# Low parts of six output weight halves a layer made by a GpSimd DMA that adds

### Which function is being tuned?

```python
merged = ga * (oa @ P['proj_a'][l]) + gb * (ob @ P['proj_b'][l]) + gc * (oc @ P['proj_c'][l])
return merged @ P['w_out'][l], ...      # w_out: 1024 x 1024
x = x + rmsnorm(m, P['mix_post_g'][l])
```

### What was edited?

For the six output halves 28 to 33 of each layer, ScalarE writes the rounded high part as before and then the same rounding negated into the room of the low part. A GpSimd DMA adds the half still in `raw` onto it. VectorE's six subtractions are dropped. TensorE and the reload of `raw` wait for the landing of the DMA, with a semaphore for each half.

```diff
+H_ADDED = H_OUT + 2
...
+        def wait_added(eng, l, h):
+            eng.wait_ge(low_added[h - H_ADDED], l * 16 + 16)
+        def wait_low(eng, l, h):
+            if h >= H_ADDED:
+                wait_added(eng, l, h)
+            else:
+                eng.wait_ge(S["half_lo"], l * H_ADDED + (h + 1))
...
                 elif j < B_B + 2 or j >= B_PROJ + 2:
-                    sp.wait_ge(S["half_lo"], l * NHALF + (last_half(j - 2) + 1))
+                    h = last_half(j - 2)
+                    if h > H_ADDED:
+                        wait_added(sp, l, h - 1)
+                    wait_low(sp, l, h)
...
+                for h in range(H_ADDED, NHALF):      # GpSimd, at the end of a layer
+                    pool.wait_ge(S["half_neg"], l * 6 + (h - H_ADDED + 1))
+                    pool.dma_start(split_half(h)[1], full_half(h), accum_op=ALU.add).then_inc(low_added[h - H_ADDED], 16)
...
                 for h in range(H_OUT + 2, NHALF):    # TensorE
                     j, c = half_block(h)
-                    pe.wait_ge(S["half_lo"], l * NHALF + (h + 1))
+                    wait_low(pe, l, h)
...
-                fn(split_half(h)[0], full_half(h), ACT.Copy).then_inc(S["half_hi"], 1)
+                m = fn(split_half(h)[0], full_half(h), ACT.Copy)
+                if h < H_ADDED:
+                    m.then_inc(S["half_hi"], 1)
+                else:
+                    fn(split_half(h)[1], full_half(h), ACT.Copy, scale=-1.0).then_inc(S["half_neg"], 1)
...
-                low_half(l, H_OUT + 2)
-                low_half(l, H_OUT + 3)
-                for h in range(H_OUT + 4, NHALF):
-                    low_half(l, h)
-                    if h == NHALF - 2:
-                        add_squares(l, 3, 0)
-                for j in (1, 2):
+                for j in range(3):
                     add_squares(l, 3, j)
```

More of the change, by code:

```diff
@@ L297, in trunk @@
         names = """ones_loaded const_loaded lg_loaded prm_loaded prm_ready sw_loaded shift_loaded lru_loaded ss_loaded hs_loaded
-        block_done full_done half_done half_hi half_lo branch_hi branch_lo merged_hi merged_lo x_new sq_ready sq_added sq_last first_done hi_ready lo_ready uh_ready sum_done rt_ready u_ready u_full silu_ready h_ready
+        block_done full_done half_done half_hi half_lo half_neg branch_hi branch_lo merged_hi merged_lo x_new sq_ready sq_added sq_last first_done hi_ready lo_ready uh_ready sum_done rt_ready u_ready u_full silu_ready h_ready
         lgexp_in lgexp_out zero_ready eps_ready pa_ready pbc_ready lora_in_ready lora_act_ready lora_done lora_ready
@@ L312, in trunk @@
         w_loaded = [sem("w_loaded0"), sem("w_loaded1")]
+        low_added = [sem(f"low_added{i}") for i in range(NHALF - H_ADDED)]
         pair_free = [sem("pair_free0"), sem("pair_free1")]
@@ L1265, in low_half @@
                 hi, lo_ = split_half(h)
-                dve.wait_ge(S["half_hi"], l * NHALF + (h + 1))
+                dve.wait_ge(S["half_hi"], l * H_ADDED + (h + 1))
                 if h == H_PROJ + 1:
```

### Where does the old version spend its time?

The page is one execution under the profiler, slowest core; times in us unless marked ns, Lnnn a source line. Parts: engine busy times, 40 slices in busy tenths (PEclk is TensorE's granted clock), DMA queues, the critical chain, the costliest instruction groups (busy, mean ns, idle before and its releaser), DMA issues.

```text
span 2144.8 us, 30974 instructions
## 1 busy us (share of the span) xinstructions
PE 2095.9 (98%) x12624; PEld 1850.4 (86%) x12624; DVE 1320.5 (62%) x1975; ACT 816.9 (38%) x932; POOL 39.2 (2%) x74
## 2 busy tenths in 40 slices
PE   7999999999999999999999999999999999999998
PEld 6999997777766699999999999877777667999998
DVE  4564586776556776555375645766765576766644
ACT  5554451212142245554354535412112422455542
POOL 1000000000000000000000000000000000000000
PEclk9999999999999999999999999999999999999999
DMA  5434431111133243444433443311111323434442
GB/s 210 155 142 155 156 118 46 51 52 68 45 110 121 91 159 117 157 150 146 171 144 144 149 160 136 105 42 60 58 50 65 121 90 130 158 117 142 152 157 103
DMA packets 38067, 252.13 MB, mean 118 GB/s; under 512 B 4720, under 2 KB 4912, under 8 KB 9424
## 3 DMA queue, kind: packets, MB, share of 16 engines
q1 hardware_dynamic: 33120, 234.60, 30.6%
q0 software_dynamic: 4848, 16.13, 2.1%
HBM read 242.05 MB, written 8.67 MB: 117 GB/s over the span
## 4 chain that ended last, share of the span: by engine, by line
PE 86%; DVE 7%; ACT 2%; DVEq 2%; issue 1%; DMA 1%; SPq 0%; ACTq 0%
PE dps L581 43%; PE dps L534 15%; PE dps L489 10%; DVE tmp L1218 2%; PE mx L679 2%; PE mx L673 2%; PE mx L681 2%; ACT tmp L895 1%; PE mx L551 1%; DMA raw<-in_wstream 1%; PE mx L789 1%; PE mx L799 1%; DVEq L1668 1%; PE mx L489 1%; PE mx L822 1%
## 5 line engine op out<-in xcount | busy, mean ns | idle before, releaser
L534 PE MATMUL dps<-u,raw 128*128 128x320 f32 x1536 | 474.8, 441 | 0.0
L581 PE MATMUL dps<-uh,whi 128*128 128x320 f32 x1408 | 430.5, 306 | 16.2 <-DVE wlo L1215 15.3
L1215 DVE TENSOR_TENSOR wlo<-raw,whi 128x2048 fp32r<-128x2048 f32 x136 | 311.8, 2292 | 214.8 <-ACT whi L895 209.7
L581 PE MATMUL dps<-uh,wlo 128*128 128x320 f32 x1408 | 434.3, 308 | 0.0
L581 PE MATMUL dps<-ul,whi 128*128 128x320 f32 x1408 | 432.9, 307 | 0.0
L895 ACT ACTIVATE whi<-raw 128x2048 fp32r<-128x2048 f32 x138 | 262.9, 1905 | 381.5 <-PE dps L581 371.4
L534 PEld LDWEIGHTS dps<-u,raw 128*128 128x128 f32 x1536 | 274.1, 192 | 89.2 <-issue 10.0
L581 PEld LDWEIGHTS dps<-uh,whi 128*128 128x128 f32 x1408 | 264.9, 188 | 20.1 <-issue 17.8
L581 PEld LDWEIGHTS dps<-uh,wlo 128*128 128x128 f32 x1408 | 264.9, 188 | 0.0
L581 PEld LDWEIGHTS dps<-ul,whi 128*128 128x128 f32 x1408 | 264.0, 187 | 0.6
L581 PE MATMUL dps<-hfh,whi 128*128 128x320 f32 x704 | 218.4, 310 | 0.0
(11 more groups left out here) (302 smaller groups left out, 3019.9 us busy)
## 6 DMA issues: line engine op xcount, KB each, us to landing
raw<-in_wstream SPq DMA_DIRECT2D x220, 1024.0 KB, 4.8
hs<-in_st_hgrn POOLq DMA_DIRECT2D x8, 512.0 KB, 3.7
out_o_hgrn<-hs POOLq DMA_DIRECT2D x8, 512.0 KB, 3.0
sw<-in_smallw POOLq DMA_DIRECT2D x2, 1024.0 KB, 6.5
ss<-in_st_rwkv POOLq DMA_DIRECT2D x8, 256.0 KB, 3.9
out_o_rwkv<-ss POOLq DMA_DIRECT2D x8, 256.0 KB, 2.3
x<-in_xT SPq DMA_DIRECT2D x4, 320.0 KB, 4.0
out_yT<-x SPq DMA_DIRECT2D x4, 320.0 KB, 2.2
```

The lines of the kernel that those rows point to most:

```text
L534: m = pe.matmul(dps[:, 2 * s + c, 0:T], w[:, k, c * P:(c + 1) * P], u[:, k, :], start=k == 0, stop=k == KD - 1, skip_group_check=True)
L581: m = pe.matmul(dps[:, 2 * half + c, 0:T], w[:, k, c * P:(c + 1) * P], v[:, k0 + k, :], start=first and k == 0 and i == 0, stop=last and k ...
L1215: return nc.vector.tensor_tensor(out, a, b, op)
```

### How fast was the old version?

| | us |
|---|---|
| median of 3 runs (2146.47 to 2147.2) | 2146.8 |
| profiled execution, its own time | 2146.61 |
| its span | 2144.8 |
| PE busy | 2095.9 (98%) |
| DVE busy | 1320.5 (62%) |
| ACT busy | 816.9 (38%) |
| POOL busy | 39.2 (2%) |
| software queue (GpSimd's transfers) | 4848 packets, 16.13 MB |

### Faster or slower?

The kernel now needs 1.2% more time.

| | before | after |
|---|---|---|
| median, us | 2146.99 (4 runs, 2146.47 to 2147.2) | 2172.35 (4 runs, 2171.09 to 2173.37) |
| span of the profiled execution, us | 2144.8 | 2169.5 |
| PE busy, us | 2095.9 | 2106.2 |
| DVE busy, us | 1320.5 | 1306.9 |
| POOL busy, us | 39.2 | 58.1 |

The ratio is 1.0115, 95% interval 1.0103 to 1.0128: slower by 25.4 us. The last row is TensorE from its third wait for merged data to the end of half 33, 180 products. It grew by 13.1 and 11.6 us, 24.7 together, and the spans differ by 24.7. The loss lies in these two stretches and nowhere else.

What follows compares the result with a forecast made beforehand. The prediction took TensorE to bound the kernel where the change acts. Half 32 coming 7.2 us late makes 14 us over two layers, plus a little for shared DMA engines: 2162 us, range 2146.3 to 2192.

Steps and rivals of the forecast that it cites:

- Nothing to gain from VectorE's relief: Output stage: dropping six VectorE subtractions of about 1.2 us a layer, done in gaps between PE's halves, takes nothing off the end.
- The extra ScalarE passes are free: Output stage: six negated ScalarE passes of 1.05 us are added; half 29's ends at 801.8 us, and no loss is charged.
- The chain through the buffer, two adds with a reload between them: Half 29's add must land before halves 32 and 33 reload; half 32 is free only for adds up to 5.4 us.
- The add's time, 9 us each: From negated pass's end to landing: 9 us, about two and a half times a plain 512 KB load's 3.7 us.
- The reload, put at 4.8 us from the median row: Loading the block of halves 32 and 33 into the same buffer, after half 29's add, takes 4.8 us.
- a little more: Loads and adds sharing the DMA engines add slightly to the 14 us of two layers, giving 2162 us.
- Predicted lateness of half 32: Output stage: with adds of 9 us, half 32's low part comes 7.2 us after TensorE needs it at 819.5.
- Half 33 follows without more: End of the output stage: after half 32, 7.2 us late, half 33 adds no further delay.
- The forecast's other case, adds that queue at 7 us each: Output stage: if adds queue at 7 us each, half 33 is some 15 us late, about 30 us in all.
- both things that the forecast named: The add is slower than a plain load because it reads both operands and its source lies in 512 B pieces.
- The strongest way to the other side: Output stage: the add lands in about 5 us, each wait stays hidden, time 2147 us; chance within 0.2% is 0.22.

### Why was the prediction right in side and range, and short in size?

The kernel became slower by 25.4 us (ratio 1.0115, interval 1.0103 to 1.0128); the forecast was slower by about 15 us, in a range that held the time.

**The main cause is the adding DMA, its landing on TensorE's way.** With the DMA replaced by a VectorE addition, and the change's negated ScalarE passes left in, the kernel took 2147.57 us, ratio 1.0001 to the kernel before. Before the change VectorE made a low part in 1.2 us right behind the rounding; now it lands 6.4 us after its issue when it runs alone, and 9.2 to 11.7 us after it beside a reload or another add. TensorE needs a low part every 3.55 us. The two output stages grew from 26.6 us each to 39.7 and 38.2, which is the whole difference of the spans, 24.7 us.

**Nothing to gain from VectorE's relief: right.** DVE lost 13.6 us of busy time and TensorE gained nothing by it. The forecast read this from TensorE's unbroken 26.59 us and not from DVE's share.

**The extra ScalarE passes are free: right**, shown by the same run with the VectorE addition.

**The chain through the buffer, two adds with a reload between them: right in form.** The chain of waits after the change shows it link by link: 6.39 us add, 8.30 us reload, 2.0 us rounding and negation, 10.55 us add. With only the last two of the six halves made by the DMA, so that no reload of that stage waits for an add, the time was 2148.44 us, ratio 1.0005.

**The add's time, 9 us each: right in the sum by luck, wrong in each.** From the end of the negated pass to the landing, the two adds of the chain were to take 18 us and took 6.7 and 10.8 in layer 0, 17.5 together (16.8 in layer 1). One number had been set where there are two cases: alone, and sharing.

**The reload, put at 4.8 us from the median row: the first step that failed.** It took 8.3 us in layer 0 and 8.7 in layer 1, for it starts when an add lands and the next two adds run beside it. That is 3.5 to 3.9 us a layer. The forecast gave "a little more" to sharing for both layers together, 1 us. Predicted lateness of half 32 was 7.2 us; it was 10.2 in layer 0 and 9.8 in layer 1.

**The clock: a term the forecast did not have.** Idle before half 32 (for 2.7 us in layer 0), TensorE did the last 48 products at first at 1.2 GHz (a granted clock of 0.51 in layer 0) and took 10.0 and 8.9 us for them instead of 7.1: 2.9 and 1.8 us. The terms then close: 10.2 + 2.9 = 13.1 in layer 0, 9.8 + 1.8 = 11.6 in layer 1. What it is worth in the time is not settled: with filler products in the waits the same 48 took 7.31 us, and the median was 2171.05 us, ratio 1.0115 as without the fillers. The Trainium skill, page "TensorE: Matmul & The Clock Gate", section "HAM oscillation — how this bites in real kernels", describes a TensorE that waits for a DMA and starts its next products at the half rate. The fall to 0.51 behind the 2.7 us wait agrees.

**"Half 33 follows without more": right here, and the weak spot.** The forecast's other case, adds that queue at 7 us each and cost about 30 us in all, has a total near the measured one by another way: the adds of halves 32 and 33 landed about 3 us apart, and TensorE did not wait for half 33. But with the block of halves 32 and 33 loaded to a place of its own, the wait for half 32 fell to 0.4 us, yet the time was still 2164.9 us (ratio 1.0084): half 33's add took 14.5 us, first behind half 32's and then beside a reload for the next FFN. In that run the adds of halves 30 to 32 landed 4.3 us apart, while TensorE needs a half every 3.55 us. So there are two limits, and where one is lifted the other holds. The chain is one; the pace of adds in a row, about 4.6 us of all engines' packet time each, is the other. From 803 to 827 us of that run the DMA share was 0.95 to 1.27, against 0.14 to 0.52 before the change.

**What makes the add long: both things that the forecast named.** With the addition left out, the pieces of 512 B the same, the ratio was 1.0034; with the addition kept but read from rows of 4 KB, 1.007. By the packets an add in pieces costs 4.6 us of the engines, a copy in pieces 3.4, an add in whole rows 2.7, and 512 KB of the plain transfers of before about 1.5.

The strongest way to the other side was an add of 5 us, with every wait hidden. The copy of half 29 without the addition did land in 5.0 us, but half 30's, beside other transfers, took 7.9, and the kernel was still slower (ratio 1.0034). A landing measured alone does not hold in a stage where transfers share the engines.

### What carries over to other kernels?

An operation moved to a DMA is priced by its landing and by what its landing lets start, not by the engine time that it frees: where a buffer is reloaded after it, its latency stands twice in the chain. A transfer's median over the whole kernel is too low a price for a stretch where the change itself adds traffic; ask what runs beside it, and whether several in a row come as fast as they are needed (here 4.3 us apart against 3.55). And 1.2 us of VectorE in a stage where VectorE waits most of the time is worth nothing to remove.

### What did the runs show of the hardware?

- An accumulating DMA of 512 KB within SBUF, 128 partitions with a source in pieces of 512 B, took GpSimd 1.53 us to issue and landed in 6.4 to 6.7 us with little or nothing beside it, 7.1 to 14.8 us beside or behind others. The plain copy in the same pieces took 0.88 us to issue, the addition from whole rows 0.84 us.
- The addition shows no packets of its own: 17328 in the queue with it and without it, while the packet time per transfer is 4.6 against 3.4 us. The Trainium skill, page "Collectives: The Full Stack", section "The bandwidth ceiling: the fold count and why AG ≠ RS ≠ AR", says of ReduceScatter against AllGather, collectives over several cores, that the adding one is slower because it needs two source reads, not because the adding costs time; the ratio measured there is 1.93. No run here separates the two reads from the addition; within SBUF the factor by packet time was about 1.3.
- The pieces cost within SBUF too: 4.6 us of packet time in 512 B against 2.7 in 4 KB, for an addition of as many bytes. The Trainium skill, page "DMA: Bandwidth & Descriptors", section "Why small descriptors are slow (HBM only)", says that transfers from SBUF to SBUF do not suffer from small descriptors; for this addition the measurement says otherwise, and it decides.
- Loads from another queue suffer with the adds: the reload of 1 MB took 8.3 and 8.7 us beside two of them, and 10.8 us in the run with a place of its own for the last block, instead of 4.8.
